# Six more slots for weight units before the first V head, with semaphores shared between slots of different times

## The diff under test

Six slots are added for the units from 8 to 47, four from unit 8 and two from unit 12. They lie in buffers that are written only later: `u_sb`, the start of the region that held x (`r2_at`), `wTs`, two pieces of `wTp`, and `vT`. A list of limits gives the last unit that each may hold. The load of unit 8 waits until x has been split and squared, and that of unit 12 for the row sums (`R_sum`). The memset of `wTp` moves on GpSimd from the start to behind unit 47, between the first and the second value page; a semaphore of its own (`qblk_zero`) now covers the memset of `qblk`. Six slots of a later stage (`X_ZERO`) take the landing semaphores of these six, and the number to wait for is counted by semaphore instead of by slot.

```diff
--- before.py
+++ after.py
@@ -93,6 +93,8 @@
 
 
 X_ONE, KEYS, X_ZERO = 5, 4, 8
+HEADS = 6
+AT_HEADS, AT_HEADS_V = RAW + 2, RAW + 6
 AT_X_ONE = U_VA + RAW
 AT_KEYS = AT_X_ONE + X_ONE
 AT_QBLK = AT_KEYS + KEYS + 4
@@ -101,7 +103,7 @@
 AT_U = AT_V + 1
 AT_WM = AT_U + 1
 AT_VT = AT_WM + 1
-EXTRA = X_ONE + KEYS + 1 + X_ZERO + 1 + 1 + 1 + 2
+EXTRA = HEADS + X_ONE + KEYS + 1 + X_ZERO + 1 + 1 + 1 + 2
 KSLOTS, VSLOTS = 4, 4
 DMA_SCRATCH = 16512
 TPB = BLK // P
@@ -204,6 +206,7 @@
 
     vnew = nc.alloc_sbuf_tensor_at("vnew", [DT, H * HD], F32, offset=r2_at)
     ee = sb("ee", [NQ, 2, SEQ], at=a)
+    wTs_at = a[0]
     wTs = sb("wTs", [P, PAGES, H * DT], at=a)
     wTn = sb("wTn", [DT, H * DT], at=a)
     S_at = a[0]
@@ -211,6 +214,7 @@
     S = sb("S", [P, PAGES * P + DT], at=a)
     q_at = a[0]
     q_sb = sb("q_sb", [M, H * HD], at=a)
+    wTp_at = a[0]
     wTp = sb("wTp", [P, H, KB, M], at=a)
     assert a[1] <= r2_end
 
@@ -302,11 +306,18 @@
 
     slot_of, unit_before = place_units(
         RAW,
-        [AT_X_ONE] * X_ONE + [AT_KEYS] * KEYS + [AT_QBLK] + [AT_X_ZERO] * X_ZERO + [AT_V, AT_U, AT_WM] + [AT_VT] * 2,
-        [U_WO - 1] * 3 + [U_UP - 1] * 2 + [UNITS] * (KEYS + 1) + limit_x + [UNITS] * 5)
-    times_filled = [slot_of[:u + 1].count(slot_of[u]) for u in range(UNITS)]
-
-    raw_at = ([raw_ring + 4 * UNIT * i for i in range(RAW)] + x_one + keys_at[:KEYS] + [qblk_at] + x_zero
+        [AT_HEADS_V] + [AT_HEADS] * 4 + [AT_HEADS_V] + [AT_X_ONE] * X_ONE + [AT_KEYS] * KEYS + [AT_QBLK] + [AT_X_ZERO] * X_ZERO + [AT_V, AT_U, AT_WM] + [AT_VT] * 2,
+        [row_at(2) + PER_D - 1, U_V - 1, U_V + 2, U_V - 1, U_V - 1, U_V - 1] + [U_WO - 1] * 3 + [U_UP - 1] * 2 + [UNITS] * (KEYS + 1) + limit_x + [UNITS] * 5)
+    SHARED = [(RAW + HEADS + X_ONE + KEYS + 1, RAW, HEADS)]
+
+    sem_of = list(range(RAW + EXTRA))
+    for late, early, n in SHARED:
+        sem_of[late:late + n] = range(early, early + n)
+    sems = [sem_of[i] for i in slot_of]
+    times_filled = [sems[:u + 1].count(sems[u]) for u in range(UNITS)]
+
+    raw_at = ([raw_ring + 4 * UNIT * i for i in range(RAW)]
+              + [u_at, r2_at, wTs_at, wTp_at, wTp_at + 4 * UNIT, vT_at] + x_one + keys_at[:KEYS] + [qblk_at] + x_zero
               + [keys_at[KEYS], u_at, wm_at, vT_at, vT_at + 4 * UNIT])
     wraw = [nc.alloc_sbuf_tensor_at(f"wraw{i}", [P, UNIT], F32, offset=o) for i, o in enumerate(raw_at)]
 
@@ -317,7 +328,8 @@
     def sem(name):
         return nc.alloc_semaphore(name)
 
-    w_landed = [sem(f"w_landed{i}") for i in range(RAW + EXTRA)]
+    landed = {i: sem(f"w_landed{i}") for i in sorted(set(sem_of))}
+    w_landed = [landed[i] for i in sem_of]
     w_hi, w_lo, w_used = sem("w_hi"), sem("w_lo"), sem("w_used")
     x_landed = [sem(f"x_landed{i}") for i in range(9)]
     wa_landed = [sem(f"wa_landed{i}") for i in range(2)]
@@ -330,6 +342,7 @@
     x_hi, x_lo, x_sq, x_sum = sem("x_hi"), sem("x_lo"), sem("x_sq"), sem("x_sum")
     ones_set, zeros_set, st_zero = sem("ones_set"), sem("zeros_set"), sem("st_zero")
     dve_c = sem("dve_chain")
+    qblk_zero = sem("qblk_zero")
     R_sum, R_root, R_ready = sem("R_sum"), sem("R_root"), sem("R_ready")
     lam_sum, lam_exp = sem("lam_sum"), sem("lam_exp")
     kv_evac, vT_ready, vt_evac = sem("kv_evac"), sem("vT_ready"), sem("vt_evac")
@@ -411,7 +424,14 @@
     @block.sync
     def _(sp):
         def load(u):
-            if u == AT_X_ONE:
+            if u == AT_HEADS:
+
+                sp.wait_ge(x_lo, 2 * KD)
+                sp.wait_ge(x_sq, 4)
+            elif u == AT_HEADS_V:
+
+                sp.wait_ge(R_sum, 1)
+            elif u == AT_X_ONE:
 
                 sp.wait_ge(w_used, U_VA)
             elif u == AT_KEYS:
@@ -514,11 +534,7 @@
     @block.gpsimd
     def _(pool):
         pl.memset(ones[:], 1.0).then_inc(ones_set, 1)
-        pl.memset(qblk[:], 0.0)
-        pool.wait_ge(x_lo, 2 * KD)
-        pool.wait_ge(x_sq, 4)
-        pl.memset(wTp[:], 0.0).then_inc(zeros_set, 1)
-
+        pl.memset(qblk[:], 0.0).then_inc(qblk_zero, 1)
         pool.wait_ge(m_landed, 160)
         for h in range(H):
             pl.tensor_tensor(wmA[:, h, :], wmA[:, h, :], mA[:], ALU.mult)
@@ -538,6 +554,9 @@
 
                 pool.wait_ge(qT_ready, 1)
             elif n == 1:
+
+                pool.wait_ge(w_used, U_V)
+                pl.memset(wTp[:], 0.0).then_inc(zeros_set, 1)
 
                 pool.wait_ge(sn_ready, 1)
             elif n == 2:
@@ -643,7 +662,7 @@
 
         def q_columns():
             act.wait_ge(qT_ready, 1)
-            act.wait_ge(zeros_set, 1)
+            act.wait_ge(qblk_zero, 1)
             diag = qblk[:].rearrange("p (h j) -> p h j", h=H)
             for i in range(2):
                 src = pb[:, 6 + i, 0:4 * M].rearrange("p (h t) -> p h t", t=M)
@@ -661,6 +680,8 @@
 
         def p_columns(h):
             act.wait_ge(pT_ready, h + 1)
+            if h == 0:
+                act.wait_ge(zeros_set, 1)
             sc.activation(wTp[:, h, :, Q0:M], pb[:, 7, 0:KB * NQ].rearrange("p (a n) -> p a n", n=NQ), ACT.Copy
                           ).then_inc(pT_evac, 1)
```

## The computation

```python
z = rmsnorm(x, lp['g_pre_mix']) @ lp['w_in']
u, va, q, k, vb = jnp.split(z, [W_A, 2 * W_A, 2 * W_A + W_B, 2 * W_A + 2 * W_B], axis=-1)
a_out = chunk_gmlp(gelu(u), rmsnorm(gelu(va)), lp['w_s'], lp['b_s'])
o = attend(q, k, vb, lam)          # softmax(q1 k1) - lam * softmax(q2 k2), on prompt or pages
mix = jnp.concatenate([a_out, b_out], axis=-1) @ lp['w_out']
h = x + rmsnorm(mix, lp['g_post_mix'])
up = rmsnorm(h, lp['g_pre_ffn']) @ lp['w_up']
c, new_hist = causal_dwconv(conv_hist, up, lp['w_conv'], lp['b_conv'])
gate, val = jnp.split(c, 2, axis=-1)
y = (jax.nn.gelu(gate) * val) @ lp['w_down']
```

## Baseline

| what | us |
|---|---|
| median of 3 runs (lowest to highest) | 876.87 (842.23 to 889.21) |
| profiled execution, its own time | 840.37 |
| span of the profile, slowest core (core 2) | 838.2 |
| TensorE busy in the span | 778.5 (93%) |
| VectorE busy | 609.2 (73%) |
| ScalarE busy | 495.4 (59%) |
| DMA bytes moved | 224.07 MB, mean 267 GB/s |

### Its profile

One profiled execution on the slowest core, in us unless ns is written; L12 is line 12 of the kernel. 1 busy time (PEld: TensorE's weight loads), 2 busy tenths in 40 slices (PEclk: granted clock), 3 DMA queues, 4 the chain that ended last, 5 costly groups with the idle time before them and its releaser, 6 DMA issues.

```text
span 838.2 us, 11971 instructions; the slowest of 8 cores (826.1 to 838.2 us)
## 1 busy us (share of the span) xinstructions
PE 778.5 (93%) x4630; PEld 547.4 (65%) x4630; DVE 609.2 (73%) x834; ACT 495.4 (59%) x656; POOL 50.4 (6%) x64
## 2 busy tenths in 40 slices
PE   5999999999999998999899998999999999999994
PEld 5977776899899875766555554655555555665452
DVE  4875454434554445299999998999989999978784
ACT  5944463324232245368587777768677768867672
POOL 0133012200112000010000000000000000000000
PEclk9999999999999999999899999999999999999997
DMA  8848678824655287499999999999999999999981
GB/s 248 263 150 258 222 276 285 293 79 103 162 174 195 86 272 244 157 274 346 341 323 309 331 338 317 341 319 342 324 327 331 329 327 328 331 329 334 326 323 36
DMA packets 64197, 224.07 MB, mean 267 GB/s; under 512 B 8909, under 2 KB 9369, under 8 KB 63913
## 3 DMA queue, kind: packets, MB, share of 16 engines
q1 hardware_dynamic: 59197, 204.97, 74.9%
q0 software_dynamic: 4944, 18.35, 6.8%
HBM read 221.86 MB, written 1.43 MB: 266 GB/s over the span
## 4 chain that ended last, share of the span: by engine, by line
PE 49%; DMA 28%; DVE 14%; ACT 3%; SPq 3%; issue 2%; DVEq 0%; ACTq 0%
DMA out_hist<-up_sb 17%; DMA wraw<-in_wstream 10%; PE pb L1315 8%; PE pb L1317 8%; DVE wl L895 8%; PE pb L1316 8%; PE pb L1206 7%; PE pb L1208 7%; PE pb L1207 7%; DMA xr<-in_xall 1%; ACT wh L613 1%; DVE cvg L1093 1%; PE pb L1401 1%; DVE up_sb L1082 1%; PE pb L1341 1%
## 5 line engine op out<-in xcount | busy, mean ns | idle before, releaser
L895 DVE TENSOR_TENSOR wl<-wraw,wh 128x1024 fp32r<-128x1024 f32 x374 | 444.4, 1221 | 109.4 <-ACT wh L613 107.8
L613 ACT ACTIVATE wh<-wraw 128x1024 fp32r<-128x1024 f32 x374 | 377.8, 1052 | 120.0 <-DMA wraw<-in_wstream 52.5
L1206 PE MATMUL pb<-xh,wh 128*128 128x260 f32 x512 | 149.3, 292 | 12.4 <-DVE xl L880 9.8
L1315 PE MATMUL pb<-wh,hh 128*76 128x512 f32 x352 | 143.3, 407 | 6.0 <-DVE wl L895 4.5
L1207 PE MATMUL pb<-xl,wh 128*128 128x260 f32 x512 | 146.6, 286 | 0.0
L1208 PE MATMUL pb<-xh,wl 128*128 128x260 f32 x512 | 146.4, 286 | 0.0
L1316 PE MATMUL pb<-wh,hl 128*76 128x512 f32 x352 | 139.7, 397 | 0.0
L1317 PE MATMUL pb<-wl,hh 128*76 128x512 f32 x352 | 139.5, 396 | 0.0
L1206 PEld LDWEIGHTS pb<-xh,wh 128*128 128x128 f32 x512 | 98.0, 191 | 18.9 <-issue 13.6
L1207 PEld LDWEIGHTS pb<-xl,wh 128*128 128x128 f32 x512 | 98.4, 192 | 0.0
L1208 PEld LDWEIGHTS pb<-xh,wl 128*128 128x128 f32 x512 | 98.3, 192 | 0.0
(11 more groups left out here) (183 smaller groups left out, 694.6 us busy)
## 6 DMA issues: line engine op xcount, KB each, us to landing
wraw<-in_wstream SPq DMA_DIRECT2D x374, 512.0 KB, 16.5
xr<-in_xall SPq DMA_DIRECT2D x7, 524.0 KB, 14.4
wraw<-in_wstream SPq DMA_DIRECT2D x4, 256.0 KB, 5.8
out_hist<-up_sb SPq DMA_DIRECT2D x44, 4.0 KB
gpm<-in_gpm POOLq DMA_DIRECT2D x1, 608.0 KB, 12.1
x_own<-in_xown POOLq DMA_DIRECT2D x1, 608.0 KB, 15.1
gpf<-in_gpf SPq DMA_DIRECT2D x1, 608.0 KB
out_y<-y_sb SPq DMA_DIRECT2D x4, 152.0 KB
```

The source lines that it names most:

```text
L613: sc.activation(wh[hi_of[u]][:], wraw[slot_of[u]][:], ACT.Copy).then_inc(w_hi, 1)
L895: v.tensor_tensor(wl[slot_of[u]][:], wraw[slot_of[u]][:], wh[hi_of[u]][:].bitcast(F32), ALU.subtract).then_inc(w_lo, 1)
L1206: mm(out, whi, xhi, start=first, stop=False)
L1315: mm(out, xhi, whi, start=first, stop=False)
```

## Measured

Change in run time: -0.9%.

The changed kernel takes 834.48 us against 842.23 us, a ratio of 0.991 (95% interval 0.989 to 0.993), which is 7.6 us less (0.009 x 842.23). Two of the five runs of the kernel before (876.87 and 889.21 us) and one of the five of the changed kernel (887.58 us, four cores at a granted clock of 0.81) were slow ones, and the ratio leaves them out. The profiled execution took 832.83 us with a span of 830.8 us on core 3, the slowest; before it was core 2 with 838.2 us.

The account below looks back on a forecast made before the run. The prediction took the six-slot weight ring, not DMA bandwidth, to hold back loads before the V heads. The profiled 840.4 us less 9 gave 831, and a small shared-DMA loss made it 833 us, range 822 to 872.

Parts of the forecast that it names:

- The ring holds loads back, not the bandwidth, and TensorE is what pays: Before the first V head, six slots delay weight loads while DMA is 0.38 busy; TensorE feels part of the waits.
- Twelve slots help because a whole run of eight is then fetched during the K pair: In the Q and U runs, twelve slots let the next eight units load while the K pair computes; most landing waits go.
- Between 40 and 165 us, TensorE streams no matmuls for 20 to 29 us: Before the V heads, matmuls were estimated to fill 96 of 125 us; part of the remainder was start-up work.
- Of ScalarE's 26.5 us of waits for landings a third comes back, 9 us: Between 40 and 165 us, about a third of ScalarE's landing waits was credited as time saved: 9 us.
- VectorE's 1.23 us per unit nearly matches TensorE's 1.2 us: Once most landing waits go, VectorE's time per weight unit nearly equals TensorE's, so only part of the waits is credited.
- A little lost to the shared DMA, 2 us: Allowance for loads sharing the DMA, raising the forecast from 831 to 833 us.
- The memset of the weights' tile costs nothing where it now stands: Behind the K heads, one instruction on an engine with much slack; the tile is first filled at 195.8 us: no cost.
- The later stages shift along: Later stages wait on the earlier path and move with it, neither better nor worse; their slots open at the same units.
- Early weight loads compete with the key pages, and the page scores could then hold TensorE up: Strongest way to slower: key pages have four slots only, so page scores delay TensorE, about 848 us; chance of slower 0.05.

Follow-up runs that it names:

- run 3: Not an experiment: the third stretch of eight Q or U weight units within each kernel; its write was done at 117.8 us before, 112.6 us changed.
- run 4: Not an experiment: the fourth stretch of eight Q or U weight units within each kernel; from its start to first `wTp` took 63.95 us before, 60.31 us changed.

## Looking back

### Why the prediction was right, and which of its steps were not

**The cause.** The weights come as a stream of units of 512 KB. Between the pairs of units for the K heads it has four runs of eight units for Q or U columns, and in these TensorE uses up a unit fastest. The kernel became 7.6 us faster because a ring of six slots was one slot too short for these runs, and the first of the added slots mends most of that: with a single extra slot the kernel ran at 0.993 of the time before, with two at 0.9909, with all six at 0.991. With the change's moves on GpSimd alone, and no added slot, it ran at 1.0001. These ratios are too close together to rank the numbers of slots; the traces rank them. From the row sums to the first write to `wTp`, which comes early in the V heads, the kernel before took 146.9 us (mean of eight cores), and 6.7 us less with one added slot, 7.3 us less with two and with six.

The chain of waits of the kernel before (start, duration, what) shows the loss in the third run:

```profile
104.15 0.24 PE pb L1315
...
105.31 0.24 PE pb L1317
105.57 5.61 DMA wraw<-in_wstream
111.20 1.07 ACT wh L613
112.30 1.24 DVE wl L895
113.58 0.46 PE pb L1315
```

TensorE begins the run at 104.15 us and has done with its first unit at 105.55 us; the slot is loaded again at once with the unit six places on, which lands after 5.61 us, is rounded by ScalarE in 1.07 us, has its low part taken by VectorE in 1.24 us, and meets TensorE at 113.58 us: a turn-round of 8.0 us. Between the two units lie five others. What TensorE takes for one is read from its matmuls in order of time, here those of the changed kernel at the start of the second run:

```profile
77.15 0.29 PE L1228 MATMUL pb<-xl,wh 128*128 128x260 f32 x1
77.28 0.28 PE L1229 MATMUL pb<-xh,wl 128*128 128x260 f32 x1
77.40 0.40 PE L1336 MATMUL pb<-wh,xh 128*76 128x512 f32 x1
77.64 0.39 PE L1337 MATMUL pb<-wh,xl 128*76 128x512 f32 x1
77.86 0.40 PE L1338 MATMUL pb<-wl,xh 128*76 128x512 f32 x1
78.10 0.39 PE L1336 MATMUL pb<-wh,xh 128*76 128x512 f32 x1
78.32 0.40 PE L1337 MATMUL pb<-wh,xl 128*76 128x512 f32 x1
78.56 0.39 PE L1338 MATMUL pb<-wl,xh 128*76 128x512 f32 x1
78.79 0.40 PE L1336 MATMUL pb<-wh,xh 128*76 128x512 f32 x1
```

Six matmuls start 0.23 us apart: 1.39 us for a unit, 6.9 us for five. In the third run eight transposes of q lie between them as well, 0.5 us. So TensorE stood 8.0 - 6.9 - 0.5 = 0.6 us, and the trace of the kernel before has that as its idle time ahead of the late unit:

```profile
113.58 0.46 PE L1315 MATMUL pb<-wh,xh 128*76 128x512 f32 x1 [0.60 <-DVE wl L895]
```

In the second run of the kernel before the landing took 6.64 us, the turn-round 9.1 us, the loss 2.1 us:

```profile
81.64 0.24 PE pb L1317
81.90 6.64 DMA wraw<-in_wstream
88.56 1.07 ACT wh L613
89.66 1.24 DVE wl L895
90.94 0.46 PE pb L1315
```

A seventh slot puts 6 x 1.39 = 8.3 us between the two units, above the shorter of these turn-rounds, and an eighth 9.7 us, above both.

How much each run gives is read from the starts of the first matmul of each run (us, mean of eight cores; each stretch takes in the K units behind its run, the last one also the first V units):

| slots | run 1 to 2 | run 2 to 3 | run 3 to 4 | run 4 to first `wTp` |
|---|---|---|---|---|
| 6 (before) | 25.59 | 24.34 | 27.32 | 63.95 |
| 12 from the third run on | 25.87 | 24.30 | 26.78 | 60.27 |
| 7 | 24.17 | 22.79 | 26.74 | 60.80 |
| 12 (changed) | 24.14 | 22.73 | 26.74 | 60.31 |

The six slots thus bring 1.5, 1.6, 0.6 and 3.6 us, together 7.3 us: half of the gain lies in the fourth run and behind it. There, in the slowest core of the kernel before, four units in a row came late, the last two of the run and both of the K pair:

```profile
143.03 0.45 PE L1315 MATMUL pb<-wh,xh 128*76 128x512 f32 x1 [0.93 <-DVE wl L895]
...
145.66 0.46 PE L1315 MATMUL pb<-wh,xh 128*76 128x512 f32 x1 [1.01 <-DVE wl L895]
...
148.92 0.39 PE L1206 MATMUL pb<-xh,wh 128*128 128x260 f32 x1 [1.06 <-DVE wl L895]
...
152.46 0.39 PE L1206 MATMUL pb<-xh,wh 128*128 128x260 f32 x1 [0.38 <-DVE wl L895]
```

The ten weight loads issued there from 127.7 to 147.3 us took 5.5 to 12.5 us to land, against 4.8 to 6.6 us for the ten around the second run, and eight of the 16 key pages were fetched in the same stretch. That the pages are what made the landings longer is likely but not shown. Nor is it shown why the seventh slot alone brings 3.15 us there, when one more unit of cover is 1.39 us.

**Point by point.**

- *The ring holds loads back, not the bandwidth, and TensorE is what pays.* Right, though around the fourth run the DMA engines of the kernel before were close to full as well (0.91 busy from 140 to 160 us). They went from 0.38 to 0.90 busy between 40 and 60 us with the same bytes in all, 224.07 MB. With the six slots opened only from the third run of eight on, the kernel kept 4.0 of the 7.3 us, nothing in the first two runs and all that the last two give (see the table), so each run pays for itself, and no single head start is behind it.
- *Twelve slots help because a whole run of eight is then fetched during the K pair.* Wrong as a measure of what is needed: seven slots hold less than a run of eight, and brought 6.7 of the 7.3 us. The turn-round of a slot is the measure.
- *Between 40 and 165 us, TensorE streams no matmuls for 20 to 29 us.* Too high. I took 0.1 us for a matmul of 260 columns and 0.2 us for 512, from a slice in which 96 of the 205 matmuls were small page scores; the starts in the trace are 0.12 and 0.23 us apart, and 32 page scores take 1.01 us. The kernel before thus streamed 472 x 0.121 + 192 x 0.23 + 224 x 0.032 = 108 us of the 125, and 17 us were left. By the Trainium skill ("TensorE: Matmul & The Clock Gate", section "Wait — 56ns, not 53.3ns?") starts lie 215.7 ns apart at 512 columns on the warm clock. The rows here, at a granted clock of 1.00, the level of 2.4 GHz, have 0.23 us, and the measurement decides.
- *Of ScalarE's 26.5 us of waits for landings a third comes back, 9 us.* The size was about right (7.3 us from the row sums to the V heads), the reasoning was not, and that a third of the waits came near it was luck: no row of the kernel before gave that share. With one added slot some 14 us of these waits were left (13 to 16 us by core) and 6.7 us were gained. ScalarE works up to four units ahead of TensorE, and a wait costs nothing until that lead is used up.
- *VectorE's 1.23 us per unit nearly matches TensorE's 1.2 us.* TensorE takes 1.39 us, so VectorE has slack in these runs, and with twelve slots TensorE waited 0.4 us for the 512-column matmuls in all.
- *A little lost to the shared DMA, 2 us.* With all six slots the row sums came at 47.2 us instead of 46.5 us; with one or two added slots, or with the six opened late, they came at 46.4 to 46.5 us. So about 0.7 us was lost at the start, and whether the shared DMA took it is not shown.
- *The memset of the weights' tile costs nothing where it now stands.* Right: 2.14 us at 168.1 us, 19 us ahead of the first write.
- *The later stages shift along.* Right: 6.6 us ahead at the V heads, 7.0 us at the up projection, 7.6 us in the measured time. That tail has the DMA engines 0.9 busy or more from about 360 us nearly to the end, and its further slots open only when the units of the V heads have been used.
- *Early weight loads compete with the key pages, and the page scores could then hold TensorE up (about 848 us).* The pages took longer to land and TensorE was not held up. Between 40 and 165 us, issues with KB and median us to landing, the kernel before and the changed one:

```profile
wraw<-in_wstream SPq DMA_DIRECT2D x42, 512.0 KB, 5.5
pg<-in_kpages,idx POOLq DMA_INDIRECT x16, 7.0
```

```profile
wraw<-in_wstream SPq DMA_DIRECT2D x46, 512.0 KB, 7.4
pg<-in_kpages,idx POOLq DMA_INDIRECT x16, 9.1
```

Both kinds of load take about 2 us longer when more units are asked for at once, though SyncE issues one and GpSimd the other. The Trainium skill ("DMA: Bandwidth & Descriptors", section "Issuing engines are not separate DMA queues") says that such loads run on the same 16 engines and interleave; the trace agrees, with 7.0 and 9.1 us. In neither trace does TensorE wait for a page.

### What to carry to other kernels

Size a ring by the turn-round of one slot (free, landed, converted, first used) against the consumer's work on the units in between, in the stretch where a unit is used up fastest; here 8.0 to 9.1 us against five units of 1.39 us called for one or two more slots, and a further four brought nothing. Look first at the run in which landings take longest: half of the gain was there. The sum of an upstream engine's waits for landings does not tell the gain, since a converter that works ahead absorbs waits up to its lead; the consumer's own idle time, and the spacing of its instructions, do. The time gained was kept in the later stages, where the DMA engines are full (6.6 us at the V heads, 7.0 us at the up projection); there too a slot opens by progress, when earlier units have been used.

### What the runs showed of the hardware

Matmuls with fp32r operands started 0.121 us apart at 260 columns and 0.23 us at 512 with the clock granted in full, although the trace gives each a duration of 0.28 and 0.40 us: the mean time of one in the groups is not the pace, which is read from the starts. The kernel before took 842.2 us in the runs of the result and about 835 us in those of the experiments, 0.8% apart, nearly as large as the effect studied; so only ratios against runs of the kernel before taken beside each experiment are used.
